# Own block of a bidirectional retention and mLSTM layer: eight weight remainders on GpSimd, transposes of three heads one piece later

### What is the reference?

```python
def mixer(h, init, latent, w_in, conv_w, ...):
    proj = h @ w_in
    rq, rk, rv, rg, mqk, mv, mo, mgate = jnp.split(proj, cuts, axis=-1)
    ...
    o_ret = o_f + flip_t(o_b)                       # two retention scans
    ret_y = group_norm(jnp.transpose(o_ret, (0, 2, 1, 3)), ret_gn_g) * jax.nn.silu(rg.astype(F32))
    mqk = jax.nn.silu(centred_conv(mqk, conv_w))
    ...
    h_ml = h_f + flip_t(h_b)                        # two mLSTM scans
    ml_y = group_norm(jnp.transpose(h_ml, (0, 2, 1, 3)), mlstm_gn_g) * jax.nn.sigmoid(mo.astype(F32))
    out = jnp.concatenate([ret_y, ml_y], -1).astype(h.dtype) @ w_out

def group_norm(h, g):
    mu = jnp.mean(hf, -1, keepdims=True)
    var = jnp.mean(jnp.square(hf - mu), -1, keepdims=True)
    y = (hf - mu) * lax.rsqrt(var + EPS)
    return y.reshape(B, T, H * D) * g.astype(F32)
```

### What was edited?

Eight of the 32 remainders (pieces 10, 13, 16, 19, 22, 25, 28, 31) are subtracted by GpSimd instead of VectorE, with a semaphore of their own; TensorE waits for the one that belongs to the piece. The roots of the variances stay on GpSimd, now placed by piece number between those subtractions. The transposes of mLSTM heads 0, 1 and 2 and the gating on VectorE that reads them come one piece later; head 3 keeps its place, as the pieces end there.

```diff
+    BY_POOL = range(RET + 2, len(PIECES), 3)
...
+        w_low_pool = m.sem("w_low_pool")
...
+        def low_count(n):
+            return sum((j in BY_POOL) == (n in BY_POOL) for j in range(n + 1))
...
             for n, (kind, j) in enumerate(PIECES):
                 slot = n % RING
-                pe.wait_ge(w_lo, n + 1)
+                pe.wait_ge(w_low_pool if n in BY_POOL else w_lo, low_count(n))
...
-                    if n == ML + 6 + 3 * h:
+                    if n == min(ML + 7 + 3 * h, len(PIECES) - 1):
                         flip(HEADS + h)
...
             def split_weights(n):
+                if n in BY_POOL:
+                    return
                 dve.wait_ge(w_hi, n + 1)
...
-                    if n == ML + 7 + 3 * h:
+                    if n == min(ML + 8 + 3 * h, len(PIECES)):
                         finish_mlstm(h)
...
-            for u in range(2 * HEADS):
+            def root(u):
                 pool.wait_ge(var_ready, u + 1)
                 v = stat[:, u % 2, ROOT, :]
                 pool.tensor_tensor(v, v, keep["power"][:, 0:1].to_broadcast([P, STILES]), ALU.pow).then_inc(root_ready, 1)
+            for n in range(len(PIECES) + 1):
+                if n + AHEAD in BY_POOL:
+                    i = n + AHEAD
+                    pool.wait_ge(w_hi, i + 1)
+                    pool.tensor_tensor(w[:, i % RING, 1, :], w_raw[:, i % RING, 1, :], w[:, i % RING, 0, :].bitcast(F32),
+                                       ALU.subtract).then_inc(w_low_pool, 1)
+                for h in range(HEADS):
+                    if n == RET + 6 + 2 * h:
+                        root(h)
+                    if n == ML + 6 + 3 * h:
+                        root(HEADS + h)
```

### What does the profiler show before the change?

One profiled execution on the slowest core, in us unless ns is written; L12 is line 12 of the kernel. 1 busy time (PEld: TensorE's weight loads), 2 busy tenths in 40 slices (PEclk: granted clock), 3 DMA queues, 4 the chain that ended last, 5 costly groups with the idle time before them and its releaser, 6 DMA issues. The chain is left out here.

```text
span 940.7 us, 13358 instructions; the slowest of 8 cores (915.3 to 940.7 us)
## 1 busy us (share of the span) xinstructions
PE 852.9 (91%) x5176; PEld 761.9 (81%) x5176; DVE 568.5 (60%) x1155; ACT 367.2 (39%) x630; POOL 29.3 (3%) x30
## 2 busy tenths in 40 slices
PE   4667899999999999996999989897889999999993
PEld 4556788897979788885689878676879999999993
DVE  1869656464656556467799775675356557744331
ACT  2553633333433424334653333434244545433320
POOL 1004000000000000000000000000000000000000
PEclk9977999999999999997999999998888889899997
DMA  8984321415141322352979424422626664455423
GB/s 243 299 256 130 105 71 51 137 35 142 35 141 41 115 66 75 107 152 98 289 105 282 156 67 117 97 87 68 212 87 200 223 203 145 149 162 162 147 67 51
DMA packets 60878, 126.42 MB, mean 134 GB/s; under 512 B 8264, under 2 KB 33608, under 8 KB 60176
## 3 DMA queue, kind: packets, MB, share of 16 engines
q1 hardware_dynamic: 60592, 125.46, 45.9%
q10 hardware_dynamic: 224, 0.12, 0.0%
HBM read 115.25 MB, written 10.17 MB: 133 GB/s over the span
## 5 line engine op out<-in xcount | busy, mean ns | idle before, releaser
L125 PE MATMUL oth_acc<-oth_w,oth_hT 128*128 128x512 f32 x336 | 135.1, 402 | 0.0
L126 PE MATMUL oth_acc<-oth_w,oth_hT 128*128 128x512 f32 x336 | 134.8, 401 | 0.0
L127 PE MATMUL oth_acc<-oth_w,oth_hT 128*128 128x512 f32 x336 | 134.6, 401 | 0.0
L125 PE MATMUL mlp_acc<-mlp_yT,mlp_w 128*128 128x294 f32 x320 | 104.6, 327 | 7.5 <-DVE mlp_yT L2217 5.4
L126 PE MATMUL mlp_acc<-mlp_yT,mlp_w 128*128 128x294 f32 x320 | 102.9, 321 | 0.0
L127 PE MATMUL mlp_acc<-mlp_yT,mlp_w 128*128 128x294 f32 x320 | 102.8, 321 | 0.0
L125 PE MATMUL mlp_acc<-mlp_fT,mlp_w 128*128 128x294 f32 x256 | 77.1, 301 | 0.0
L127 PEld LDWEIGHTS oth_acc<-oth_w,oth_hT 128*128 128x128 f32 x336 | 64.6, 192 | 15.3
L125 PEld LDWEIGHTS oth_acc<-oth_w,oth_hT 128*128 128x128 f32 x336 | 65.1, 194 | 14.4
L126 PEld LDWEIGHTS oth_acc<-oth_w,oth_hT 128*128 128x128 f32 x336 | 64.9, 193 | 14.3
L126 PE MATMUL mlp_acc<-mlp_fT,mlp_w 128*128 128x294 f32 x256 | 76.4, 298 | 0.0
(11 more groups left out here) (296 smaller groups left out, 1827.2 us busy)
## 6 DMA issues: line engine op xcount, KB each, us to landing
first_raw<-in_w_ff SPq DMA_DIRECT2D x32, 512.0 KB, 4.2
mlp_raw<-in_w_ff SPq DMA_DIRECT2D x32, 512.0 KB, 4.0
oth_ada<-in_w_ada SPq DMA_DIRECT2D x96, 128.0 KB, 2.3
own_w_raw<-in_w_heads SPq DMA_DIRECT2D x24, 512.0 KB, 5.0
oth_stage<-in_w_ada SPq DMA_DIRECT2D x8, 1024.0 KB, 12.7
x<-in_x_other SPq DMA_DIRECT2D x6, 1040.0 KB, 8.3
oth_w_raw<-in_w_in SPq DMA_DIRECT2D x8, 512.0 KB, 13.4
oth_w_raw<-in_w_in SPq DMA_DIRECT2D x4, 1024.0 KB
```

The lines of the kernel that those rows point to most:

```text
L125: pe.matmul(acc, left(1, k), right(0, k), start=(first and k == 0), stop=False)
L126: pe.matmul(acc, left(0, k), right(1, k), start=False, stop=False)
L127: last = pe.matmul(acc, left(0, k), right(0, k), start=False, stop=(final and k == n - 1))
```

### What were the times without the change?

| what | value |
|---|---|
| time, median of 2 runs | 964.66 us (937.0 and 992.32) |
| profiled execution | 942.45 us; span of its slowest core 940.7 us |
| TensorE, VectorE, ScalarE, GpSimd busy in the whole span | 852.9, 568.5, 367.2, 29.3 us |
| TensorE busy, 480 to 520, to 560, to 600, to 640 us | 39.77, 37.30, 38.14, 37.58 us of 40 each |
| VectorE busy, the same stretches | 35.04, 31.98, 26.50, 24.30 us |
| GpSimd busy, the same stretches | 0.00, 1.91, 2.54, 1.70 us |
| granted TensorE clock, the same stretches | 1.00, 0.96, 0.96, 1.00 |

### What did the forecast say?

TensorE was taken to set the pace, busy 152.8 of 160 us. About 5 us from transposes and 1 us at most from remainders gave 5 to 6 us less: 936 us from 942.45 us, range 927 to 964 us.

### What happened to the run time?

The kernel now needs 1.0% more time.

The changed kernel takes 947.75 us (median of 14 runs; 13 runs of the kernel before beside it: 938.38 us), ratio 1.0101 with a 95% interval of 1.0074 to 1.0128: about 9.5 us slower. The medians hold all runs, the ratio leaves the disturbed ones out.

What follows compares the result with a forecast made beforehand.

Steps and rivals of the forecast that it cites:

- the later transposes return about 5 us: mLSTM heads 0 to 2: transposes behind the next piece give the normalising chain over 3 us more, returning about 5 us.
- four of five waits: TensorE's waits at transposes for the normalised head, 6.2 us in five; most of four returned, the last head's 0.43 us stays.
- moving the remainders is worth up to 1 us: Eight remainders take 9.8 us from VectorE, none on TensorE's path; 1 us at most through earlier score and normalising steps.
- the two parts add up: Whole change: about 5 us from later transposes and 1 us at most from moved remainders sum to 5 to 6 us less.
- the strongest way to the other side: GpSimd slows VectorE's steps and delivers remainders late, eight pieces stall TensorE: 945 to 950 us; no chance of its own given.
- second half: At the eight moved pieces: GpSimd delivers its remainders late, so each piece stalls TensorE 1 to 2 us.

### Why was the prediction wrong?

The prediction was 5 to 6 us less than before, 936 us; the change cost about 9.5 us (ratio 1.0101, interval 1.0074 to 1.0128). Its base, one execution of 942.45 us, lay 4 us above the median of 13 later runs, 938.38 us. Below, a hold is a VectorE step that stands until GpSimd's subtraction ends; the time of the mLSTM heads runs from the first product of piece 22 to that of piece 30, as the median of eight cores; waits are those of TensorE's matmuls.

**The main cause.** While GpSimd subtracts a remainder (2.5 us), a VectorE step whose inputs lie in SBUF alone (the on-chip memory that both engines read) is held until it ends: the gate step of an mLSTM head, a scaling of its output gate, took 2.51 us instead of 0.37. Behind it VectorE weighs the pairs of scores of that head, and with the later transposes these are what TensorE waits for next. Two such meetings, with the other six remainders back on VectorE, take the mLSTM heads from 52.3 us (later transposes alone) to 60.5 us; the same two subtractions begun behind that chain leave them at 52.3 us. The changed kernel has 60.9 us there, the kernel before 56.3.

**Step: the later transposes return about 5 us.** Right in direction; the size came near partly by luck. Done alone they take the mLSTM heads from 56.3 to 52.3 us. The 5 us were to come from four of five waits, but only three of these belong to moved heads (2.10, 1.46 and 1.45 us of the weight loads); the fourth is a retention head's. And some of the wait moves to the weighed pairs (2.3 us in two waits instead of 4.3 us in three for the normalised heads), which the sum did not have. So the waits return about 2.4 us. The other 1.6 us come from a clock that no longer falls behind the first transpose, which the sum did not have either. The times of that kernel can't confirm the gain (ratio 0.9965, interval 0.9874 to 1.0055).

**Step: moving the remainders is worth up to 1 us, as none lies on TensorE's path.** This is the step that failed. It counted the 9.8 us that leave VectorE and not what GpSimd does to the rest of VectorE. Five groups of VectorE steps grew from 8.6 to 20.3 us. The eight remainders on GpSimd alone made the kernel slower than before (ratio 1.0114, interval 1.0014 to 1.0215) and the block 5.6 us longer in the mean of the cores; 3.2 of these lie between pieces 17 and 18, where the clock swings most. Nor did the move keep the order: on VectorE the remainder of piece 25 stood behind the weighing of the pairs (594.88 us, the weighing from 593.27); on GpSimd it begins ahead of it (598.67 us, the weighing from 603.58). The remainder that does stand on TensorE's path, 1.23 us just ahead of the normalising, is piece 24's and was not among the eight: in the changed kernel it stands there still.

The Trainium skill states the rule: by the page "SBUF — State Buffer", section "Who interferes with whom", VectorE and GpSimd share a pair of ports that one of them locks for a whole instruction, and VectorE contends where it has two SBUF inputs or reads one in a two-port mode. The trace agrees: the held steps are a tensor-scalar from SBUF (2.51 us for 0.37) and tensor-tensors with both inputs in SBUF (2.15 us for 0.47), and a convolution step with its input in the accumulators kept its 0.51 us. Whether that tensor-scalar ran in a two-port mode no run here shows.

**Step: the two parts add up.** They did not. In the mLSTM heads the remainders alone cost 1.3 us and the later transposes alone gave 4.0 us, 2.7 us less by addition; together they cost 4.6 us (medians). Before, TensorE stood at each head's transpose, and VectorE weighed the pairs while TensorE went through scores and another product: with the remainders moved alone, a hold of 2.1 us left a wait of 1.1 us there. With the transpose moved too, TensorE reaches the weighed pairs sooner, so the hold adds to its wait in full, 1.3 to 3.5 us.

**The rest of the price is TensorE's clock.** The changed kernel in stretches around the first of these waits (us, then busy us of PE, PEld, DVE, ACT, POOL, then granted clock, DMA share, GB/s):

```profile
596.00:601.70 5.70, 5.70 (x36) 4.54 (x34) 5.52 (x9) 2.59 (x7) 2.52 (x1) 1.00 0.33 101
601.70:605.20 3.50, 0.11 (x1) 0.00 (x0) 3.43 (x12) 1.51 (x6) 0.00 (x0) 0.96 0.74 245
605.20:609.20 4.00, 3.89 (x19) 3.22 (x19) 1.91 (x5) 1.68 (x4) 0.00 (x0) 0.61 0.16 67
609.20:613.00 3.80, 3.80 (x25) 2.92 (x25) 0.63 (x5) 0.00 (x0) 0.00 (x0) 1.00 0.00 0
```

Behind the wait the granted clock is 0.61 for 4 us, that is, mostly the lower level of 1.2 GHz. On a core with the plain case the output of such a head takes 7.1 us (599.94 to 607.07) where it took 5.4 us before (597.97 to 603.39): 1.7 us lost behind each wait. A hold of 2.1 us and 1.7 us of slow clock make 3.8 us a head; from piece 22 to 30 such cores lose 59.7 - 52.3 = 7.4 us against the later transposes alone, for two heads. On other cores the slow clock lasted longer and the output took up to 9.9 us, which makes the spread to 65.1 us.

**The retention heads lost too, by the same kind of meeting.** With eight remainders on GpSimd, a rotated query (tensor-tensor from SBUF) takes 2.15 us instead of 0.47, and a retention head's transpose waits 2.1 us for it through the normalising behind it; with none or only two on GpSimd it waits 0.5 us at most. The next wait, for weighed values, shrinks from 1.9 to 0.8 us, so at equal clock this is worth some 0.6 us (13.5 for 12.9 us from piece 17 to 18 at a clock of 1.00), and the stretch ahead of it 1.3 us more (63.3 for 62.0 us on the quickest cores). What the clock adds there differs from core to core, and why is open.

**Step: the strongest way to the other side.** It was named, with 945 to 950 us, which holds the measured time: GpSimd working beside VectorE slows VectorE's steps. It had no chance of its own and no weight in the sum. Its second half, late remainders that stall TensorE at each of the eight pieces, did not happen: no TensorE wait in the changed kernel's own block names a GpSimd remainder. Since its price was counted from those eight stalls, that it held the time is in part luck.

### What carries over to other kernels?

Before work goes from VectorE to GpSimd, list the VectorE steps that will run in those microseconds. Those that read SBUF alone may stand for as long as the GpSimd instruction; here 9.8 us moved away and 11.7 us of holding came back. What counts is which chain the held step lies on: the same two subtractions begun where VectorE waits for TensorE, or reads from the accumulators, cost the mLSTM heads nothing (52.3 us with them and without). Work that moves to another engine also loses the place that it had in the old engine's order, so the new start has to be set by hand. And two edits that act on one wait are best measured apart, as one can lay bare a chain that the other lengthens.

### What was not expected of the hardware?

A held VectorE step looks in the profile like a long busy step, with no wait beside it: the gate group is 5.8 us busy for 1.5, with 0.0 us idle before it. Only its spread (368 to 2,512 ns for one shape) and the GpSimd row beside it give it away.

The hold was the same at nearly every meeting. In the five kernels with remainders on GpSimd, on all cores, the steps with all tensor inputs in SBUF that began during a subtraction ended 0.1 to 0.3 us behind its end; those with an input in the accumulators kept their time. The exception is a tensor-tensor that began within 0.2 us of GpSimd's start and kept its 0.45 us: there it was the subtraction that took longer, 2.7 to 2.8 us instead of 2.4 to 2.5.

TensorE's clock also fell behind a wait of 1.9 us: in the kernel before, the slowest core had waited so long at the first mLSTM head's transpose, and the granted clock of the next 4 us was 0.62, mostly the lower level. It did not fall every time: behind one wait of 3.2 us, on one core of the kernel with two remainders begun at once, the head's output ran at 1.00 throughout.

```profile
586.80:588.00 1.20, 1.20 (x11) 1.18 (x9) 0.00 (x0) 1.20 (x3) 0.77 (x1) 1.00 0.77 314
588.00:590.50 2.50, 0.64 (x4) 0.27 (x2) 2.48 (x6) 2.43 (x6) 0.00 (x0) 0.93 0.37 41
590.50:594.50 4.00, 4.00 (x13) 2.10 (x12) 3.93 (x12) 1.11 (x4) 0.00 (x0) 0.62 0.27 108
```

That slow stretch is part of what the later transposes alone gave back, as with them the granted clock of the mLSTM heads was 1.00 on all cores.
